# Moving a channel reorder from a DRAM round trip to TensorE, and re-spacing the work between scan units, in a two-layer hybrid decoder on eight cores

## The chip, the cores and the metric

The kernel runs on the 8 NeuronCores of one Trainium2 chip. Each core computes its own share and nothing is exchanged. The metric is device time in microseconds (us) of the slowest core. One prompt sequence of 2048 positions and 128 sample positions (16 sequences of 8) fall to each core, so every activation has NT = 2176 columns.

## The reference

Two layers, each of a token mixer and a convolutional FFN. The change lies in the mixer's branches alone. Per layer and token:

```python
proj = x @ w_in      # u 512 | gmlp u 256 | gmlp v 256 | pool 512 | 3 gates of 1024
# A: SSM, 32 groups x 16 channels, 64 complex states a group
h = scan(a * h + B u);  y = Re(C h) + D u
z = gelu(y);  y_a = z * sigmoid(z @ w_glu + b_glu)
# B: chunks of 128 positions, 4 heads
y_b = gelu(u_g) * (tril(W_s) @ LN(gelu(v)) + b_s)
# C: causal means over 2/4/8/16 positions minus the token, a map per group
y_c = (windowed_mean(p) - p) @ w_pool * scale
mix = (sum_i sigmoid(gate_i) * (y_i @ w_br_i)) @ w_o
x1 = LN(alpha*x + mix);  x_out = LN(alpha*x1 + ConvFFN(x1))
```

## The kernel before

Per layer there are stages: the branches (the stage that the change touches), a merge that multiplies gates and branch outputs (line 1263 and 1275), the output projection with LN, and the FFN. Activations lie transposed, channels on partitions; positions are cut in tiles 0 to 3 of 512 columns and tile 4 of 128 sample columns.

The SSM is computed in blocks of 8 positions. For that, u must lie with 16 channels times 8 positions on the partitions (tile U, two halves h of 1024 positions), while the projection gives 128 channels on the partitions (tile ust). Before, the reorder is a round trip: SyncE writes ust to DRAM (du) and reads it back in the other order (lines 1138 and 1143). Tables are built on VectorE at the start of each layer: XT (transposed by XTR on TensorE to Xt, the input map), CA (the output map), and from CA by KP a kernel kz, which goes through DRAM (td, traw; lines 1150 and 1155) and a copy on ScalarE (t_order, line 743) into the Toeplitz blocks Tt.

Eight scan units n = 0 to 7 (two halves of four) then run. For each, TensorE makes X(n) (line 500, 16 matmuls) into PSUM banks 4 and 5; VectorE scans it (S(n), lines 949 to 974) and writes planes; TensorE makes Y(n) (lines 516 and 521, 40 matmuls) into banks 6 and 7; ScalarE applies gelu; SyncE writes z to DRAM and reads it back for the GLU. Between Y(n) and X(n+2) TensorE works through a hand-written list, `fills[n]`: v and g projections (VP, GP, tile by tile), the pooling projection (PP), the window sums as band matrices (BAND), the pooling map (PM), the spatial mixing (MIX). All of these share PSUM banks 0 to 3, taken in a fixed ring: a product may start once the engine that evicts has emptied the bank four places back. VectorE does LN of v and MG (the gating sum, which consumes MIX) behind each S. Every engine's program is in order.

After Y(7) the GLU of half 0 (GLU(0), GLUS for the samples) is finished, and the merge starts (first product at line 1263), which waits for those sigmoids and for its first weights wf, loaded by the POOL queue.

Names for the steps: UP(t) projects u of tile t; ring order before is UP(0..4), XTR, KP, X(0), VP(0), GP(0), PP(0), then the units.

Of the kernel before, what the change touches and what calls it, by code (L numbers as in the profile page):

```python
# [11 lines left out]
ALU = mybir.AluOpType  # L12
# [82 lines left out]
def _build(nc, st):  # L95
# [51 lines left out]
    du = [[nc.dram_tensor(f"du{i}{h}", [512, 8, (128, 144)[h]], BF16, kind="Internal").ap() for h in range(2)] for i in range(L)]  # L147
# [35 lines left out]
    iot = mem("iot", [128, 128])  # L183
    spm = [mem(f"spm{l}", [128, NSP]) for l in range(L)]
# [25 lines left out]
    d_xb = [pool_sem(f"d_xb{i}") for i in range(5)]  # L210
    outs_n = [0]
# [26 lines left out]
    for l in range(L):  # L238
# [16 lines left out]
        traw = at("traw", 26112, [128, 32, 128], BF16)  # L255
# [10 lines left out]
        zf = [[at(f"zf0{q}", (59904, 64000, 51712, 55808)[q], [128, 1024]) for q in range(4)],  # L266
# [33 lines left out]
        zst = at("zst", 168448, [128, 8, 128])  # L300
        ry = at("ry", TB, [128, 1024])
# [6 lines left out]
        pi_ = at("pi", 172544, [128, 16, 9])  # L308
        gl = at("gl", 173120, [128, 2, 16])
        hpv = at("hpv", 173248, [128, 2, 16])  # L310
        ini = at("ini", 173376, [128, 2, 16])
# [6 lines left out]
        d_uw = [sem(f"d_uw{h}" + N) for h in range(2)]  # L318
        d_ur = [sem(f"d_ur{h}" + N) for h in range(2)]
# [4 lines left out]
        (ring_full, u_out, v_out, g_out, xt_out, xs_out, p_out, b_out, bias_out, k_out, mix_out, yc_out, sg_out, sgs_out) = [  # L324
            sem(nm + N) for nm in ("ring_full", "u_out", "v_out", "g_out", "xt_out", "xs_out", "p_out", "b_out", "bias_out", "k_out",
# [17 lines left out]
        first_fill = (("v", 0), ("g", 0), ("p", 0))  # L343
        fills = ((("xs", 0), ("b", 0), ("mb", 0), ("m", 0), ("v", 1), ("w", 0), ("g", 1)),
# [5 lines left out]
        def banks_of(kind, k):  # L350
# [4 lines left out]
            if kind in "pb":  # L355
                return [(kind, k, e) for e in range(4 if k < 4 else 1)]
# [1750 lines left out]
```

## Time and profile before

| | us |
|---|---|
| median of 2 runs | 2338.69 (2332.31 to 2345.07) |
| the profiled execution | 2345.86 |
| its span, slowest core (core 5) | 2344.2 |
| spans of all cores | 2314.5 to 2344.2 |
| TensorE busy | 2067.6 (88%) |
| VectorE busy | 1523.7 (65%) |
| ScalarE busy | 991.2 (42%) |

The busy share is an average over stages. In the page's row of 40 slices (58.6 us each), TensorE stands at 5, 6, 8, 5 tenths in the first four slices, which hold layer 0's branches, and at 9 in most slices of the merge and the FFN. The branches come twice: from 24 to 255 us, and from 1203 to 1419 us.

### The profile page before, as it was taken

Reading aid. Unit: us, or ns where it says so; the run is one execution under the profiler, and the core shown is the slowest. Engines: PE = TensorE matmul, PEld = TensorE weight load, DVE = VectorE, ACT = ScalarE, POOL = GpSimd, SP = SyncE. Lnnn points to the kernel's source line nnn. Section 1 sums busy time; section 2 is a strip of 40 time slices with the busy share of each in tenths; the row PEclk is TensorE's granted clock in tenths of the full one; section 3 lists DMA queues with packets and bytes.
Section 4 is the critical chain, followed back from the end, with each engine's and each line's share of the span. In section 5 each row is a group of like instructions: output and inputs, shape, how many; then the busy total and the mean of one; then the engine's idle time right before and its main releaser. Section 6 shows DMA issues by size and latency. Waiting matters only on the chain. (4 is left out here: it accounts for less than half of the span.)

```text
span 2344.2 us, 35668 instructions; the slowest of 8 cores (2314.5 to 2344.2 us)
## 1 busy us (share of the span) xinstructions
PE 2067.6 (88%) x12032; PEld 1011.0 (43%) x12032; DVE 1523.7 (65%) x2324; ACT 991.2 (42%) x1589; POOL 171.0 (7%) x216
## 2 busy tenths in 40 slices
PE   5685999999699999899648958999997999998994
PEld 2443444444344444444415533444443444444443
DVE  7366644446799999633476575444477999995344
ACT  4442332326554555333445423322375545552333
POOL 2000100002200000000110010000021000000000
PEclk9786899999799999999868959999998999999997
DMA  9603453113243322113255133621322433211122
GB/s 171 144 19 92 100 112 64 38 42 121 93 76 65 70 41 41 57 39 106 96 113 132 28 104 79 120 57 38 99 81 76 82 72 68 41 32 56 63 88 101
DMA packets 135582, 182.82 MB, mean 78 GB/s; under 512 B 44494, under 2 KB 85678, under 8 KB 133068
## 3 DMA queue, kind: packets, MB, share of 16 engines
q0 software_dynamic: 25232, 70.46, 17.7%
q1 hardware_dynamic: 110172, 110.08, 15.2%
q8 instruction: 100, 1.64, 0.3%
q14 instruction: 78, 0.64, 0.1%
HBM read 196.91 MB, written 54.51 MB: 107 GB/s over the span
## 5 line engine op out<-in xcount | busy, mean ns | idle before, releaser
L1789 PE MATMUL ps<-xb,wup 128*128 128x512 bf16 x2816 | 650.5, 392 | 31.0 <-DVE y L1875 15.7
L1875 DVE SCALAR_TENSOR_TENSOR y<-ps,spm,y 128x1023 f32<-128x1023 f32 (+1 forms) x352 | 428.2, 1274 | 25.2 <-ACT y L1826 24.8
L1789 PEld LDWEIGHTS ps<-xb,wup 128*128 128x128 bf16 x2816 | 278.8, 100 | 382.7 <-issue 123.5
L1913 PE MATMUL ps<-gb,wdn 128*128 128x512 bf16 (+1 forms) x1760 | 333.7, 353 | 13.2 <-DVE y L1875 13.2
L1288 ACT ACTIVATE th<-ps,halfb 128x512 f32<-128x512 f32 (+1 forms) x240 | 149.6, 624 | 359.6 <-PE ps L1263 358.1
L1263 PE MATMUL ps<-xb,wm 128*128 128x512 bf16 (+1 forms) x1440 | 293.5, 347 | 0.0
L1913 PEld LDWEIGHTS ps<-gb,wdn 128*128 128x128 bf16 x1760 | 159.7, 99 | 186.6 <-issue 33.7
L1300 DVE SCALAR_TENSOR_TENSOR mA<-th,ps 128x512 f32<-128x512 f32 (+1 forms) x160 | 97.2, 608 | 176.4 <-PE ps L1275 171.1
L1826 ACT ACTIVATE y<-ps,spm 128x1024 f32<-128x1024 f32 x176 | 211.4, 1216 | 0.2 <-issue 0.2
L1263 PEld LDWEIGHTS ps<-xb,wm 128*128 128x128 bf16 x1440 | 130.3, 98 | 135.9
L1801 ACT ACTIVATE y<-y 128x1024 f32<-128x1024 f32 x88 | 93.0, 1057 | 117.5 <-DVE y L1882 117.5
L1896 PE MATMUL ps<-mg,wo 128*128 128x512 bf16 (+1 forms) x640 | 124.7, 357 | 0.0
L402 PE MATMUL ps<-xb,w_first 128*128 128x512 bf16 (+1 forms) x320 | 67.7, 379 | 59.1 <-DMA w_first<-w_in 56.1
L1841 DVE TENSOR_TENSOR gb<-y,y 128x1024 bf16<-128x1024 f32 x88 | 107.8, 1226 | 9.5 <-DVE y L1882 0.5
L1263 PE MATMUL ps<-xb,wf 128*128 128x512 bf16 (+1 forms) x480 | 103.6, 361 | 10.4 <-ACT sg L788 6.3
L1667 DVE SCALAR_TENSOR_TENSOR xy<-xy,ps 128x512 f32<-128x512 f32 (+1 forms) x48 | 29.3, 619 | 119.5 <-PE ps L1913 60.9
L1300 DVE SCALAR_TENSOR_TENSOR mB<-th,ps 128x512 f32<-128x512 f32 (+1 forms) x80 | 48.6, 608 | 72.2 <-ACT th L1288 61.8
L1896 PEld LDWEIGHTS ps<-mg,wo 128*128 128x128 bf16 x640 | 58.7, 100 | 65.1 <-issue 17.4
L1824 ACT COPY csp<-ps 128x2 f32<-128x2 f32 x88 | 14.1, 160 | 160.8 <-PE ps L1789 150.9
L431 PE MATMUL ps<-w_p,xb 128*128 128x512 bf16 x272 | 72.2, 431 | 0.0
L402 PEld LDWEIGHTS ps<-xb,w_first 128*128 128x128 bf16 x320 | 30.6, 104 | 96.1 <-issue 76.8
L1263 PEld LDWEIGHTS ps<-xb,wf 128*128 128x128 bf16 x480 | 44.5, 100 | 60.6 <-issue 22.0
(289 smaller groups left out, 2498.4 us busy)
## 6 DMA issues: line engine op xcount, KB each, us to landing
wup<-w_up POOLq DMA_DIRECT2D x44, 512.0 KB, 5.2
wm<-w_m POOLq DMA_DIRECT2D x12, 1088.0 KB, 10.0
res<-xh SPq DMA_DIRECT2D x24, 512.0 KB, 2.8
xy<-res SPq DMA_DIRECT2D x24, 512.0 KB, 5.9
wdn<-w_dn POOLq DMA_DIRECT2D x22, 512.0 KB, 7.6
res<-xy SPq DMA_DIRECT2D x18, 512.0 KB, 2.8
dz<-zst SPq DMA_DIRECT2D x16, 512.0 KB, 3.3
zf<-dz SPq DMA_DIRECT2D x16, 512.0 KB, 5.3
```

Source lines behind the costliest of these rows:

```text
L402: i = pe.matmul(b[:, 0:n], w[:, k, j0:j0 + 128], xb[:, k, c0:c0 + n], start=k == 0, stop=k == KC - 1)
L431: i = pe.matmul(b, xb[:, k, cb:cb + 128], w_p[:, k], start=k == 0, stop=k == KC - 1)
L1263: x = pe.matmul(bank(2 * loc % 8)[:, 0:n], w[:, 8 * br + k, :], xb[:, k, c0:c0 + n], start=k == 0, stop=k == KC - 1)
L1288: A.ok(act.activation(th[g % 4][:, 0:n], bank(2 * loc % 8)[:, 0:n], AF.Tanh, bias=halfb[l][:, 8 + br * 8 + dc:9 + br * 8 + dc], scale=0.5) ...
L1300: V.ok(dve.scalar_tensor_tensor(b if i == 0 else a, th[g % 4][:, 0:n], 1.0, bank((6 * s + 2 * i + 1) % 8)[:, 0:n], ALU.add, ALU.mult), mul ...
L1789: x = pe.matmul(slot(nn)[:, 512 * hf:512 * hf + 512], w[:, k, j, :], xb[:, k, c0:c0 + 512], start=k == 0, stop=k == KC - 1)
L1801: A.ok(act.activation(g, g, AF.Gelu_apprx_tanh), gelu_done)
L1826: A.ok(act.activation(yv[set_of[(kind, p)]][j][:], slot(use + j)[:], AF.Identity, bias=sp_[:, SP_CB + ch:SP_CB + ch + 1], scale=taps(ch)[2 ...
L1841: V.ok(dve.tensor_tensor(gb[:, phys(p), c0:c0 + (128 if kind == "S" else 1024)], a, b, ALU.mult), mult_done)
L1875: tok[j] = V.ok(dve.scalar_tensor_tensor(y, slot(use + j)[:, 0:1024 - sh], taps(ch)[2 - sh], y, ALU.mult, ALU.add), tap_done if sh == 2 el ...
L1896: x = pe.matmul(pb, wo[:, k, dc * 128:(dc + 1) * 128], mg[:, k, c0:c0 + n], start=k == 0, stop=k == KC - 1)
L1913: x = pe.matmul(pb, wdn[:, k, dc * 128:(dc + 1) * 128], gb[:, phys(k), c0:c0 + n], start=k == 0, stop=k == NPAIR - 1)
```

## The change

It has three parts. (1) The round trip over du goes; REORDER(h) multiplies ust by shifted slices of a 0/1 matrix, shuf, on TensorE, and ScalarE copies the results to U. (2) PP works by blocks of 128 positions and is spread over all units; YS (the samples' Y) goes through the ring and has a buffer of its own. (3) MIX(n) and MG(n) move into unit n+1, and the gate projection GP(n) with them. The order of the table work on VectorE changes too, traw moves to ust's place, and reads of z move.

```diff
+    G.ok(pool.memset(shuf[:], 1.0))
+    G.own()
+    for i in range(4):
+        rows = shuf[32 * i:32 * i + 32]
+        G.ok(pool.affine_select(rows, rows, [[128, 2], [1, 136]], ALU.is_equal, 0.0, base=-7, channel_multiplier=-8), shuf_done)
...
+        fills = ((("mb", 0), ("g", 0), ("xs", 0), ("p", 0), ("p", 1), ("v", 1)),
+                 (("p", 2), ("p", 3), ("b", 0), ("w", 0), ("g", 1), ("v", 2)),
...
+                 (("ys", 0), ("p", 10), ("p", 11), ("p", 12), ("g", 4)),
+                 (("b", 2), ("p", 13), ("p", 14), ("w", 2)),
+                 (("p", 15), ("p", 16), ("b", 3), ("w", 3)),
+                 (("b", 4), ("w", 4), ("l", 0)))
...
+            def REORDER(h):
+                pe.wait_ge(u_out, (8, 16, 20)[h])
+                pe.wait_ge(shuf_done, 4)
+                src, n0, n = ust[min(h, 1)], (0, 0, 128)[h], (128, 128, 16)[h]
+                for e in range(2):
+                    if h < 2:
+                        b = [free("uu", h, 4 * e + i4).rearrange("p (q k) -> p q k", q=4) for i4 in range(4)]
...
+                    for t in range(8):
+                        for i4 in range(4):
+                            r = slice(32 * i4, 32 * i4 + 32)
+                            i = pe.matmul(b[i4], shuf[r, e, 7 - t:135 - t], src[r, :, t, n0:n0 + n], start=t == 0, stop=t == 7)
...
-            for ti in range(5):
-                UP(ti)
+            UP(0)
+            UP(1)
+            UP(2)
+            REORDER(0)
+            KP()
+            UP(3)
             XTR()
-            KP()
             X(0)
+            UP(4)
+            REORDER(1)
+            REORDER(2)
...
             for n in range(8):
                 if n < 7:
                     X(n + 1)
+                if 0 < n < 6:
+                    MIX(n - 1)
                 Y(n)
...
-            u_write(0)
-            u_read(0)
-            u_write(1)
             sp.wait_ge(k_out, 1)
...
+                if n == 6:
+                    filled(sp, "p", 16, 0)
+                    z_read(0, 2)
+                    z_read(0, 3)
```

On TensorE the start of a layer reads as follows in the kernel before (w_first is the weight of u, XT, cb and bbz are tables; each row is a line, its operands, its shape and its count).

```order
L402 MATMUL ps<-xb,w_first 128x512 x128
L402 MATMUL ps<-xb,w_first 128x128 x32
L475 MATMUL ps<-ident,XT_84 128x128 x32
L548 MATMUL ps<-cb_0_88,bbz_87 32x16 x2
L550 MATMUL ps<-CA_130,bbz_87 32x112 x2
...
L500 MATMUL ps<-U_0_133,Xt_131 64x128 x16
L418 MATMUL ps<-w_g_92,xb 128x256 x32
L402 MATMUL ps<-xb,w_g_92 128x512 x16
L431 MATMUL ps<-w_p_93,xb 128x512 x32
L500 MATMUL ps<-U_0_133,Xt_131 64x128 x16
```

The same place in the changed kernel, up to X(1):

```order
L416 MATMUL ps<-xb,w_first 128x512 x96
L460 MATMUL ps<-ust_0_81,shuf 128x512 x64
L574 MATMUL ps<-cb_0_95,bbz_94 32x16 x2
L576 MATMUL ps<-CA_137,bbz_94 32x112 x2
...
L416 MATMUL ps<-xb,w_first 128x512 x32
L505 MATMUL ps<-ident,XT_91 128x128 x32
L529 MATMUL ps<-U_0_140,Xt_138 64x128 x16
L416 MATMUL ps<-xb,w_first 128x128 x32
L460 MATMUL ps<-ust_0_82,shuf 128x512 x64
L460 MATMUL ps<-ust_0_82,shuf 128x64 x64
L432 MATMUL ps<-w_g_99,xb 128x256 x32
L529 MATMUL ps<-U_0_140,Xt_138 64x128 x16
```

REORDER (L460) stands behind three tiles of UP and behind the last one; KP has moved ahead of XTR; GP(0) and PP(0) no longer stand ahead of X(1).

On ScalarE, the changed kernel copies Tt ahead of the copies of U's second half (each row waits for what its bracket names: d_tr are the four reads of traw).

```order
L748 CAST Xt_138<-ps 128x512 [waits ring_full_0] x8
L715 CAST ust_0_82<-ps 128x8x16 [waits ring_full_0] x4
L725 COPY magu_0_134<-mag_0_158 128x4x127 [waits magz_0,mag8_done_0]
L725 COPY magu_0_135<-mag_0_158 128x4x127 [waits magz_0,mag8_done_0]
L778 COPY Tt_136<-traw_92 128x1024 [waits XT_done_0,d_tr0_0]
L778 COPY Tt_136<-traw_92 128x1024 [waits d_tr1_0]
L778 COPY Tt_136<-traw_92 128x1024 [waits d_tr2_0]
L778 COPY Tt_136<-traw_92 128x1024 [waits d_tr3_0]
L764 CAST U_0_141<-ps 128x4x128 [waits ring_full_0] x8
L767 CAST U_0_141<-ps 128x2x4x16 [waits ring_full_0] x4
L734 ACTIVATE vg_98<-ps 128x512 [waits ring_full_0] x2
```

Before, the copies of v and g of tile 0 stood ahead of the copy of Tt, and U was not written by ScalarE at all.

On VectorE, unit 1 in the changed kernel (from the last row of its scan to the next scan; t and yb are MG's tiles, vnb the normalised v):

```order
L1010 TENSOR_TENSOR planes_150<-tB_145,St_115 128x4x127
L1020 BN_STATS st_0_129<-vg_98 128x6 x4
L1023 BN_AGGR mv_130<-st_0_129 128x2 x4
L168 TENSOR_SCALAR ve_131<-mv_130 128x4
L1054 SCALAR_TENSOR_TENSOR t_0_146<-ps,spm_48,bct_126 128x512
L1058 TENSOR_TENSOR yb_89<-t_0_146,ug_97 128x512
L1054 SCALAR_TENSOR_TENSOR t_0_147<-ps,spm_48,bct_126 128x512
L1058 TENSOR_TENSOR yb_89<-t_0_147,ug_97 128x512
L1036 TENSOR_SCALAR vnb_119<-vg_98,mv_130,rs_132 128x256 x4
L985 TENSOR_TENSOR tA_144<-ps,Ct_114 128x1024
```

Before, vnb stood ahead of MG's four rows, and those consumed the mixing of the same tile; now they consume the mixing of the tile before and stand between ve and vnb.

## Rows read from the trace of the kernel before

**Rows 1.** Busy time by stage; the second line names the columns.

```profile
core 5: us, PE busy (x) PEld busy (x) DVE busy (x) ACT busy (x) POOL busy (x), PEclk, DMA share, GB/s
24.00:255.00 231.00, 171.28 (x1504) 95.44 (x1504) 145.71 (x224) 90.70 (x154) 18.49 (x20) 0.78 0.51 107
255.00:1202.00 947.00, 866.51 (x4512) 411.51 (x4512) 611.94 (x934) 401.99 (x639) 74.35 (x92) 0.93 0.30 71
1202.00:1418.00 216.00, 167.63 (x1504) 93.42 (x1504) 151.37 (x227) 92.11 (x154) 18.27 (x20) 0.81 0.42 98
```

**Rows 2.** Timeline, TensorE, layer 0: start, length in us; in brackets the idle time before.

```profile
24.17 33.15 PE L402 MATMUL ps<-xb,w_first 128*128 128x512 bf16 x160 [24.17 <-DMA w_first<-w_in]
...
76.99 1.07 PE L500 MATMUL ps<-U,Xt 128*64 128x128 bf16 x16 [14.41 <-DMA U<-du]
...
98.09 0.27 PE L516 MATMUL ps<-U,Tt 128*128 128x128 bf16 x2 [2.73 <-ACT Tt L743]
```

**Rows 3.** Timeline, ScalarE: u of tile 2 (both layers), Toeplitz copies of layer 0.

```profile
48.72 0.59 ACT L686 CAST ust<-ps 128x512 bf16<-128x512 f32 x1 [1.14 <-PE ps L402]
...
95.93 7.81 ACT L743 COPY Tt<-traw 128x1024 bf16<-128x1024 bf16 x4 [8.37 <-DMA traw<-td]
...
1230.84 0.59 ACT L686 CAST ust<-ps 128x512 bf16<-128x512 f32 x1 [1.14 <-PE ps L402]
```

**Rows 4.** Timeline, SyncE's queue: writes and reads of the Toeplitz blocks, both layers.

```profile
70.11 14.10 SPq L1150 DMA_DIRECT2D td<-kz  x8
...
86.40 9.19 SPq L1155 DMA_DIRECT2D traw<-td  x4
...
1246.81 4.38 SPq L1150 DMA_DIRECT2D td<-kz  x8
...
1253.25 7.92 SPq L1155 DMA_DIRECT2D traw<-td  x4
```

**Rows 5.** Timeline, TensorE, layer 1: X(0) and the first product of the merge.

```profile
1245.48 0.64 PE L500 MATMUL ps<-U,Xt 128*64 128x128 bf16 x16
...
1418.87 2.84 PE L1263 MATMUL ps<-xb,wf 128*128 128x512 bf16 x8 [3.16 <-ACT sg L788]
```

**Rows 6.** Timeline, TensorE, layer 0: Y(2), the pooling projection after it, Y(5).

```profile
147.99 0.27 PE L516 MATMUL ps<-U,Tt 128*128 128x128 bf16 x2 [2.09 <-DVE planes L974]
...
150.36 8.52 PE L431 MATMUL ps<-w_p,xb 128*128 128x512 bf16 x32
...
223.40 0.37 PE L516 MATMUL ps<-U,Tt 128*128 128x128 bf16 x2 [5.96 <-DVE planes L974]
```

**Rows 7.** Timeline, VectorE, layer 0: a table product, then unit 2 and what follows.

```profile
36.25 2.28 DVE L893 TENSOR_TENSOR big<-bb,pi 128x2048 f32<-128x2048 f32 x1
...
138.82 1.23 DVE L949 TENSOR_TENSOR tA<-ps,Ct 128x1024 f32<-128x1024 f32 x1
...
147.84 1.41 DVE L984 BATCH_NORM_STATS2 st<-vg 128x6 f32<-128x256 f32 x4
...
151.40 1.38 DVE L1000 TENSOR_SCALAR vnb<-vg,mv,rs 128x256 bf16<-128x256 f32 x4 [1.39 <-POOL rs L1110]
159.48 0.75 DVE L1018 SCALAR_TENSOR_TENSOR t<-ps,spm,bct 128x512 f32<-128x512 f32 x1 [6.70 <-PE ps L563]
...
162.78 1.23 DVE L949 TENSOR_TENSOR tA<-ps,Ct 128x1024 f32<-128x1024 f32 x1
```

**Rows 8.** Timeline, TensorE, layer 0: the sample states' X products.

```profile
104.47 1.88 PE L485 MATMUL ps<-U,Xt 128*64 128x16 bf16 x64 [3.21 <-ACT xtk L733]
```

**Rows 9.** Timeline, TensorE, layer 0: start of the merge, and GLU(1).

```profile
255.15 3.06 PE L1263 MATMUL ps<-xb,wf 128*128 128x512 bf16 x8 [3.16 <-ACT sg L788]
...
286.88 7.07 PE L589 MATMUL ps<-zb,wglu 128*128 128x512 bf16 x32
295.96 2.92 PE L1263 MATMUL ps<-xb,wf 128*128 128x512 bf16 x8 [2.01 <-ACT sg L780]
```

**Rows 10.** Transfers of the merge's first weights (tile wf), layer 0.

```profile
DMA to landing us min/median/max: 10.3/11.2/12.1
```

More of the change, by code:

```diff
@@ L183, in _build @@
     iot = mem("iot", [128, 128])
+    shuf = mem("shuf", [128, 2, 136], BF16)
     spm = [mem(f"spm{l}", [128, NSP]) for l in range(L)]
@@ L265, in _build @@
         zb = [at("zb0", 43520, [128, 4, 1024], BF16), at("zb1", 164352, [128, 4, 1024], BF16)]
-        zf = [[at(f"zf0{q}", (59904, 64000, 51712, 55808)[q], [128, 1024]) for q in range(4)],
+        zf = [[at(f"zf0{q}", 51712 + 4096 * q, [128, 1024]) for q in range(4)],
               [at(f"zf1{q}", 95744 + 4096 * q, [128, 1024]) for q in range(4)]]
@@ L623, in pe_branches @@
                         XS()
+                    elif kind == "ys":
+                        YS()
                     elif kind == "mb":
@@ L627, in pe_branches @@
                         BAND(k)
-                    elif kind == "m":
-                        MIX(k)
                     elif kind == "v":
@@ L638, in pe_branches @@
                     elif kind == "l":
-                        GLU(0, range(4 * k, 4 * k + 4))
-                        if k:
-                            GLUS()
+                        GLU(0, range(8))
+                        GLUS()
             for s in range(4):
@@ L796, in act_branches @@
             rotation(1)
-            for ti in range(1, 5):
-                u_evict(ti)
+            u_evict(1)
+            u_evict(2)
+            uu_evict(0)
+            u_evict(3)
             xt_evict()
+            u_evict(4)
             magu_fill(0)
             magu_fill(1)
+            t_order()
+            uu_evict(1)
+            uu_evict(2)
             gelus_v(0)
-            gelus_g(0)
-            t_order()
-            p_evict(0)
             for n in range(8):
                 gelu_y(n)
-                if n == 4:
-                    gelu_ys()
                 if n < 6:
@@ L822, in act_branches @@
                         pm_evict(k)
-                    elif kind == "l" and n == 6:
-                        tanhs(0, range(2))
-            tanhs(0, range(2, 8))
+                    elif kind == "ys":
+                        gelu_ys()
+            tanhs(0, range(8))
             tanhs_s()
@@ L1067, in dve_branches @@
                 if n == 0:
-                    sample_states()
+                    gate_bias()
+                if 0 < n < 6:
+                    MG(n - 1)
                 if n <= 4:
```

199 lines of the change are left out of this document (96 added, 103 removed), and 6 rows, old and new, of the table fills.

## The prediction, on record before the changed kernel ran

> **What bounds the kernel now.** I read the busy time by stage first, then the timelines of each engine inside the stage that the change touches. The branches take 231 us in layer 0 and 216 us in layer 1, with TensorE busy for 171 and 168 us of them at a granted clock of 0.78 and 0.81; the stage after them runs at 0.93 and is not touched [rows 1]. So at most some 60 and 48 us of idle TensorE time, plus what a fuller engine gains in clock, are to be had. The timeline shows where it idles. In layer 0 it waits 14.41 us for U to come back from DRAM, then for the copy of Tt [rows 2], whose reads SyncE could only issue at 86.40 us, behind 14.10 us of td writes [rows 4]. In units 1 to 3 each Y waits about 2.1 us for the scan [rows 6], because VectorE stands 6.70 us waiting for MIX and only then does MG and the next scan [rows 7]. In units 5 and 6 the list is empty and Y waits 5.96 us [rows 6]. The merge starts at 255.15 us and at 1418.87 us [rows 5, 9]. These two moments carry the result: all behind them stays as it is.
>
> **The start of a layer.** I count from A, the end of the last copy of u's tile 2: 48.72 + 0.59 = 49.3 us in layer 0 and 1231.4 us in layer 1 [rows 3]. UP(0..2) is as before up to there.
>
> The unknown price is REORDER(h): two rounds (e) of 32 matmuls of 512 columns, each over a quarter of the array's rows. A full 128x512 matmul takes 7.07/32 = 0.221 us [rows 9], so without any overlap of the four row groups a round takes 7.1 us, with full overlap 1.8. The nearest row is X(n), which uses the halves of the columns: 16 matmuls of 128 columns in 0.64 us are 40 ns each [rows 5]; Y(2), on whole columns, took 40 matmuls in 150.36 - 147.99 = 2.37 us, 59 ns each [rows 6]. Two groups thus give 1.5 of 2, three quarters of the ideal. Four groups at the same yield give 3: a round of 2.4 us. Against it speaks that Y's planes products use row halves and show no gain at all over a full matmul, though each brings weights of its own for only 128 columns.
>
> The Trainium skill (page TensorE: Matmul & The Clock Gate, section Part 3: Packing small matmuls) gives 3.07 times for four row tiles with 512 columns; by that a round would be 2.3 us and the sum would hardly move.
>
> Between rounds TensorE waits for ScalarE, since a round takes all four banks of the ring: four copies of 0.59 us, started 0.5 apart, 2.2 us. The steps from A:
> - round 2.4, copies 2.2, round 2.4, first copy 0.7: KP starts at A + 7.7.
> - KP and XTR together took 76.99 - 14.41 - (24.17 + 33.15) = 5.3 us [rows 2]; between them now stand kz (1.2) and, since VectorE's order puts the second half of XT behind kz, three products of 2.3 (6.9) [rows 7]. UP(3), 32 x 0.221 = 7.1 us, is hidden under those. With 0.5 of hand-offs X(0) starts at A + 21.6: 70.9 us instead of 76.99, and 1253.0 us instead of 1245.48 [rows 2, 5].
> - kz is ready at A + 10.9. The td writes took 14.10 us in layer 0, beside du traffic, and 4.38 in layer 1; I take 4.4 in both since du is gone. Reads follow 2.1 later for 7.9 [rows 4], and with 5 us of landing the last is in by A + 29.
> - ScalarE reaches the copies of Tt after X(0), UP(4) (32 small matmuls, 1.9), and 2.2 of small copies, at A + 25.7, and needs 7.81 [rows 3]: A + 33.5. The copies of REORDER(1)'s first round stand behind them. This is the new wait: TensorE has done that round at A + 27 and idles 7 us. Queued behind it are the second round, REORDER(2), VP(0) and Y(0).
> - Then copies 2.2, round 2.4, copies 2.2; REORDER(2), 64 matmuls of 64 columns, 1.9 by 64 XS matmuls in 1.88 us [rows 8] or 3.8 by 59 ns each, I take 2.6; bank 0.5; VP(0), 32 matmuls of 256 columns, 3.5 at full clock and 7 at half, I take 4.5. VP(0) ends at A + 48, which I call T: 97.3 us and 1279.4 us.
>
> The POOL queue's five shuf operations stand ahead of the loads of xb tiles 1 to 4 and of the copy on VectorE that the tables need. That costs some 2 us on VectorE and nothing in time, covered by VectorE's wait for KP; without the cover it would be 2 us once.
>
> **The units, from T.** TensorE does X(1), Y(0), MIXB, GP(0) and XS in 9 us, and the end of the sample states on VectorE waits for XS: S(1) starts at T + 10. From there VectorE needs per unit S 9.0, LN 2.2 (151.40 - 1.39 - 147.84), MG 3.3 (162.78 - 159.48) and the last LN step 1.5: 16.0 [rows 7], without the 6.70 and 1.39 us of waits, because MIX is early and MG covers POOL's square root. Before, a unit took 162.78 - 138.82 = 24.0 us. Units 1 to 3 are 48; unit 4 about 17 (short LN, small state work); unit 5 with the short MG 11; units 6 and 7, S with its start values alone, 9.7 each. Y(7) adds 2.4: T + 107.8. TensorE has in unit 1, at 0.221 us a full matmul, two PP 3.5, GP 3.5, VP 3.5, with X, MIX and Y 3.5 [rows 5, 6] and BAND and PM some 2.9: 16.9, in units 2 to 4 between 14.7 and 16; it is nearly as full as VectorE. PP is 8.52 us for a tile now although 32 x 0.221 is 7.1 [rows 6, 9], the rest being half clock after the wait. For such losses I add 3: Y(7) ends at T + 111.
>
> **The tail.** BAND(4), PM(4): 2. GLU(0) now runs in one piece, paced by the sigmoids as GLU(1) is, 295.96 - 286.88 = 9.1 [rows 9], and 1.4 for the samples: T + 123.5. The first wf load stands on POOL behind the bank of PM(4): T + 113 + 0.6 + 11.2 [rows 10], T + 125. I take T + 125: the merge starts at 222.3 us instead of 255.15 and at 1404.4 instead of 1418.87. That is 32.8 + 14.5 = 47.3 us. The span of 2344.2 us becomes 2297 and the run of 2345.86 becomes 2298.6; the median of the two runs shown is 7.2 us lower, so the same step gives 2338.69 - 47.3 = 2291.4, say 2292.
>
> ScalarE's copies in front of the second round are a cost of their own: 2.2 us against a round of 2.4.
>
> The Trainium skill (page TensorEngine Tiling (Array Packing), section PSUM Bottleneck) warns that after a 4x gain on TensorE the evacuation of PSUM may become the limit; the trace's 0.59 us a copy agrees, and the sum has it.
>
> **Rivals.**
> - *Fewer losses than I put in.* TensorE stays at full clock: REORDER(2) and VP(0) save 1.7 us, the 3 us of losses go, and wf comes 2 earlier: 6.7 us a layer, 2279. For it: with no wait the pace is 0.221 throughout. Against it: both engines are near full, and each small wait shows on the other.
> - *Row groups don't overlap.* A round is 7.1. Three of the four rounds of a layer are on the path, 4.7 more each: 14 a layer, 2320. For it: Y's row halves. Against it: X's column halves.
> - *The Toeplitz trip in layer 0 stays slow*, 14.1 and 9.2 us because loads still fill the queues: 11 us, 2303. Against it: over 4 MB of du traffic are gone.
> - *TensorE becomes the bound of the units.* If half-clock stretches stay as in PP's 8.52 (1.4 a unit) and in Y and VP likewise (some 2.6 a unit in all), five units give 13 a layer: 2318.
> - *Slower than before.* Rounds without overlap and at the half clock (1.2 instead of 2.4 GHz), since each follows a wait: 32 x 0.442 = 14.1 us, 11.7 more on three rounds, 35 a layer, 70: 2362. It decides from a round of about 10.3 us on (47.3 / 6 = 7.9 above 2.4). For it: the clock of 0.78. Against it: the waits inside REORDER(0) are only some 2 us, after 20 us of dense work.
>
> **Numbers.** The forecast has 0.46; fewer losses 0.19; no overlap 0.12; slow trip 0.08; TensorE bound 0.12; slower 0.03. About 2% is what a measurement of this kernel can tell from no change; that is 2292, so the forecast lies on the line and half of it counts on each side: faster 0.42, within 2% 0.55, slower 0.03. The range holds fewer losses with some room below and goes up to the two rivals near 2320: 2272 to 2322.
>
> **What would show it.** X(0) near 71 and 1253 us; rounds of L460 of 2.4 us (7 would be the second rival); ScalarE's Tt copies ending near 83 and 1265 us, with an idle TensorE of about 7 us before; S(1) to S(4) starting 16 us apart with no wait for MIX; Y(7) ending near 208 and 1390; the merge at 222 and 1404. I am wrong if td takes 14 us again, if a unit takes 18 us or more, or if the merge waits longer than 2 us for wf.

## The result and the profile after

The changed kernel took 2336.6 us in the median, beside 2348.8 us of the kernel before on the same chip: a ratio of 0.9951, with a 95% interval of 0.9935 to 0.9968. That is a gain of 11.5 us of 2338.7, where 47 were forecast, and 2% was not reached. Counted from the 2338.69 us that the forecast started from it gives 2327 us, above the range of 2272 to 2322. In some executions the cores of one die run at a lower clock; such runs are left out of all ratios, and where the profiled execution is one of them, as e_front's is, its span is left out of the table below.

The page of the changed kernel (core 5, as before), beside the span of 2344.2 us before:

```profile
span 2335.4 us, 36548 instructions; the slowest of 8 cores (2298.3 to 2335.4 us)
...
PE 2076.7 (89%) x12416; PEld 1014.4 (43%) x12416; DVE 1527.2 (65%) x2324; ACT 1008.0 (43%) x1629; POOL 173.5 (7%) x221
...
L1290 PE MATMUL ps<-xb,wf 128*128 128x512 bf16 (+1 forms) x480 | 107.1, 370 | 20.4 <-DMA wf<-w_m 16.3
```

The last line is new: over both layers the merge's first products waited 16.3 us for their weights, which they did not before.

Busy time by stage, columns as in [rows 1]; each branch stage is cut here from its first UP product to its merge:

```profile
25.80:235.40 209.60, 168.42 (x1696) 94.07 (x1696) 146.13 (x229) 100.57 (x175) 13.84 (x15) 0.89 0.49 94
...
1179.40:1406.20 226.80, 172.52 (x1696) 95.53 (x1696) 153.18 (x234) 103.16 (x178) 15.64 (x15) 0.86 0.36 73
```

From the first UP product to the merge the kernel before took 255.15 - 24.17 = 231.0 us in layer 0 and 1418.87 - 1202.75 = 216.1 us in layer 1 on this core. So on this core layer 0 became 21 us shorter and layer 1 became 11 us *longer*; the medians over all cores, in the table further down, are 12.1 shorter and 4.1 longer. The granted clock rose, to 0.89 and 0.86 [rows 1], and TensorE's busy time hardly changed.

TensorE in layer 0 (start, length; in brackets the idle time before), to be laid beside [rows 2, 6]:

```profile
50.68 1.91 PE L460 MATMUL ps<-ust,shuf 32*128 32x512 bf16 x32 [0.82 <-ACT ust L715]
54.85 2.50 PE L460 MATMUL ps<-ust,shuf 32*128 32x512 bf16 x32 [2.26 <-ACT U L764]
...
73.52 1.07 PE L529 MATMUL ps<-U,Xt 128*64 128x128 bf16 x16 [1.68 <-ACT Xt L748]
...
77.92 1.91 PE L460 MATMUL ps<-ust,shuf 32*128 32x512 bf16 x32 [0.50 <-ACT ust L715]
88.64 3.60 PE L460 MATMUL ps<-ust,shuf 32*128 32x512 bf16 x32 [8.82 <-ACT U L764]
94.50 1.04 PE L460 MATMUL ps<-ust,shuf 32*128 32x64 bf16 x64 [2.25 <-ACT U L764]
96.01 5.79 PE L432 MATMUL ps<-w_g,xb 128*128 128x256 bf16 x32 [0.47 <-ACT U L767]
...
235.45 3.57 PE L1290 MATMUL ps<-xb,wf 128*128 128x512 bf16 x8 [5.80 <-DMA wf<-w_m]
```

The 14.41 us for U [rows 2] are gone. In their place stand a wait of 8.82 us in the middle of REORDER(1) and waits of about 2.25 us for each set of four copies. T, the end of VP(0), is 101.7 us. The same places in layer 1:

```profile
1236.25 0.64 PE L529 MATMUL ps<-U,Xt 128*64 128x128 bf16 x16 [1.68 <-ACT Xt L748]
...
1240.74 1.91 PE L460 MATMUL ps<-ust,shuf 32*128 32x512 bf16 x32 [0.50 <-ACT ust L715]
1251.47 3.19 PE L460 MATMUL ps<-ust,shuf 32*128 32x512 bf16 x32 [8.82 <-ACT U L764]
1256.93 0.68 PE L460 MATMUL ps<-ust,shuf 32*128 32x64 bf16 x64 [2.27 <-ACT U L764]
1258.13 5.01 PE L432 MATMUL ps<-w_g,xb 128*128 128x256 bf16 x32 [0.52 <-ACT U L767]
```

VectorE in layer 0: LN(0) and the start of S(1), then the start of S(2), LN(2) and the start of S(3). The rows between are as in [rows 7], but the wait for MIX is gone and two others stand there:

```profile
102.66 1.41 DVE L1020 BATCH_NORM_STATS2 st<-vg 128x6 f32<-128x256 f32 x4 [19.04 <-ACT vg L734]
...
111.00 1.23 DVE L985 TENSOR_TENSOR tA<-ps,Ct 128x1024 f32<-128x1024 f32 x1
...
127.13 1.23 DVE L985 TENSOR_TENSOR tA<-ps,Ct 128x1024 f32<-128x1024 f32 x1
...
141.18 1.41 DVE L1020 BATCH_NORM_STATS2 st<-vg 128x6 f32<-128x256 f32 x4 [5.13 <-ACT vg L734]
...
148.25 1.23 DVE L985 TENSOR_TENSOR tA<-ps,Ct 128x1024 f32<-128x1024 f32 x1
```

The first wait is for the gelu of v(0). Its projection VP(0) stands behind REORDER(1) and REORDER(2) on TensorE, and its gelu behind their copies on ScalarE. From the end of this wait VectorE runs through to S(1); XS, on TensorE, is done 0.6 us before VectorE reads its result. The cores' median of this first wait is 18.2 us in layer 0 and 18.9 in layer 1; in the kernel before there is no such wait. S(1) began at 111.00 us, so unit 1 took 16.1 us, as forecast, and unit 2, with the wait for v(2), took 21.1. In layer 1 that second wait is 6.98 us on this core; the cores' medians are 5.1 and 3.8.

The merge's first weights, on POOL's queue, the four reads of z on SyncE's queue beside them, and the time from issue to landing (tile wf, layer 0, core 5), against [rows 10]:

```profile
221.03 0.61 POOL L1158 DMA_DIRECT2D wf<-w_m  x1
221.63 0.54 POOL L1161 DMA_DIRECT2D wf<-w_m  x1
```

```profile
219.65 4.15 SPq L1190 DMA_DIRECT2D zf<-dz  x4
```

```profile
DMA to landing us min/median/max: 14.1/17.8/21.5
```

The smallest of the three figures is the first load, the largest the second. Before, the two loads were issued 8.3 us apart and the reads of z were spread over units. Now the units end so close together that six transfers go out within 4.5 us.

### The profile page after: what moved, and what is told of

The parts are those of the page before. It is cut to its first block and busy times, and to the rows that moved or that the text cites. A ratio compares the mean times of both kernels' runs of the same rounds, so it can differ in the third digit from the quotient of the medians.

```text
span 2335.4 us, 36548 instructions; the slowest of 8 cores (2298.3 to 2335.4 us)
## 1 busy us (share of the span) xinstructions
PE 2076.7 (89%) x12416; PEld 1014.4 (43%) x12416; DVE 1527.2 (65%) x2324; ACT 1008.0 (43%) x1629; POOL 173.5 (7%) x221
## 3 DMA queue, kind: packets, MB, share of 16 engines
q1 hardware_dynamic: 103900, 101.17, 14.6%
## 5 line engine op out<-in xcount | busy, mean ns | idle before, releaser
L1290 PE MATMUL ps<-xb,wf 128*128 128x512 bf16 (+1 forms) x480 | 107.1, 370 | 20.4 <-DMA wf<-w_m 16.3
L1327 DVE SCALAR_TENSOR_TENSOR mB<-th,ps 128x512 f32<-128x512 f32 (+1 forms) x80 | 48.7, 608 | 85.7 <-ACT th L1315 62.1
L1923 PEld LDWEIGHTS ps<-mg,wo 128*128 128x128 bf16 x640 | 59.0, 100 | 65.8 <-issue 20.9
L1851 ACT COPY csp<-ps 128x2 f32<-128x2 f32 x88 | 14.1, 160 | 160.5 <-PE ps L1816 150.3
```

Source lines behind the costliest of these rows:

```text
L1290: x = pe.matmul(bank(2 * loc % 8)[:, 0:n], w[:, 8 * br + k, :], xb[:, k, c0:c0 + n], start=k == 0, stop=k == KC - 1)
L1327: V.ok(dve.scalar_tensor_tensor(b if i == 0 else a, th[g % 4][:, 0:n], 1.0, bank((6 * s + 2 * i + 1) % 8)[:, 0:n], ALU.add, ALU.mult), mul ...
L1923: x = pe.matmul(pb, wo[:, k, dc * 128:(dc + 1) * 128], mg[:, k, c0:c0 + n], start=k == 0, stop=k == KC - 1)
```

## The experiments

The intervals of the single ratios reach up to 2% to either side, too wide for a few microseconds. So I read each run's trace core by core. The table has medians over the eight cores of the profiled execution, in us from the start of the first UP product of a layer to the start of X(0), of the first state product of Y(1) (L548 or its like) and of the merge; and the median of the eight spans. The changed kernel taken twice shows how far such medians repeat: within about 1 us by stage and 4 in the span. Layer 1 needs more care. Ten of these runs have the same work ahead of A (the end of the last copy of u's tile 2, as in the prediction), and yet A lies between 28.8 and 32.0 us after the first UP product there, in layer 0 between 25.3 and 25.8. So a difference of up to 3 us between two runs in layer 1 can be older than the edit, and where it matters I count from A.

| run | layer 0: X(0) | Y(1) | merge | layer 1: X(0) | Y(1) | merge | span |
|---|---|---|---|---|---|---|---|
| before | 52.0 | 95.8 | 226.5 | 43.1 | 86.4 | 216.0 | 2326 |
| changed | 48.4 | 94.3 | 214.4 | 54.9 | 101.5 | 220.1 | 2313 |
| r_after (changed again) | 48.7 | 95.0 | 215.2 | 54.9 | 101.2 | 219.3 | 2309 |
| e_units | 52.0 | 90.5 | 208.5 | 43.8 | 80.6 | 194.8 | 2281 |
| e_tables | 49.6 | 90.1 | 210.3 | 46.4 | 89.1 | 206.4 | 2292 |
| e_front | 48.1 | 107.5 | 239.3 | 52.5 | 110.9 | 243.1 | – |
| e_t_late | 48.8 | 91.0 | 211.3 | 53.3 | 97.1 | 221.0 | 2307 |
| e_t_v | 49.4 | 94.6 | 215.9 | 54.7 | 99.9 | 221.4 | 2310 |
| e_xt_first | 47.5 | 94.3 | 213.6 | 51.0 | 96.8 | 216.5 | 2304 |
| e_order2 | 47.7 | 90.6 | 212.1 | 52.2 | 95.5 | 215.9 | 2303 |
| e_v_early | 48.9 | 95.3 | 212.5 | 55.3 | 101.6 | 214.2 | 2303 |
| e_wf_early | 48.3 | 95.6 | 208.9 | 53.6 | 100.7 | 217.1 | 2311 |
| e_zr_gate | 48.8 | 95.3 | 210.3 | 53.6 | 100.6 | 218.5 | 2299 |
| e_serial | 55.2 | 105.9 | 225.8 | 59.9 | 110.3 | 227.4 | 2328 |
| e_best | 53.0 | 91.2 | 200.8 | 43.2 | 80.9 | 187.6 | 2258 |

### The tail: e_wf_early and e_zr_gate

```
             for q in range(4):
+                if q == 2:
+                    pool.wait_ge(x_full, 8)
+                    filled(pool, "ys", 1, 0)
+                    pool.dma_start(out=wf[0][:], in_=w_m[l, 0])...
                 pool.wait_ge(d_zr[0][q], 16)
...
-            pool.wait_ge(x_full, 8)
-            filled(pool, "ys", 1, 0)
-            pool.dma_start(out=wf[0][:], in_=w_m[l, 0])...
```

> The changed kernel with the load of the merge's first weights (wf 0) issued on POOL ahead of the casts of z quarters 2 and 3, as soon as X(7) has been copied, instead of behind all of them. In the changed kernel it is issued at 221.03 and 1388.64 us, lands 14 and 17 us later, and the merge waits 5.80 and 10.54 us for it. Theory A (the load goes out too late and is slow, and nothing else holds the merge): it goes out at about 208 and 1376 us, lands by 228 and 1396; then the sigmoids of GLU(0), done at about 231.7 and 1398.5 us, release the merge: 3.7 and 7.8 us earlier, 11.5 in all, span about 2324, ratio to the kernel before about 0.990. Rival B (early issue only moves it among the writes and reads of z, which then delay the casts and the units): the merge starts where it did, within 2 us, ratio 0.995.

Measured: ratio 0.9912 (0.9846 to 0.9977). In layer 0 the slowest core, 3, issued the load at 204.69 us, and no core's merge waits for the weights any more, but all of them for the sigmoids (TensorE, core 3):

```profile
234.15 1.89 PE L1291 MATMUL ps<-xb,wf 128*128 128x512 bf16 x8 [2.05 <-ACT sg L823]
```

From the end of Y(7) to the merge the cores' median falls from 19.4 to 14.9 us and from 18.4 to 13.4. Theory A holds in mechanism, and nearly in size: 4.5 and 5.0 us, 9.5 found where 11.5 were expected from the slowest core's waits. The merge itself comes 5.5 us sooner in layer 0 but only 3.0 in layer 1, where this profile's units take 103.0 us instead of 100.2 from Y(1) to the end of Y(7); the granted clock of that stage was 0.83 in it and 0.86 in the changed kernel's (medians).

```
                     sp.wait_ge(yb_done, 10)
+                    sp.wait_ge(d_wf[0], 16 * (l + 1))
                     z_read(1, 1)
```

> The changed kernel with SyncE's four reads of the second half of z held until the first merge weights (wf 0) have landed. It tells what makes that load take 14 to 17 us here where it took 10 to 12 in the kernel before. Theory A (the four reads share the DMA engines with it): it lands in 11 to 12 us, the merge starts 3 to 5 us earlier in each layer (232 and 1401), while the casts of z's second half come some 10 us later, behind the merge's start; span about 2328. Rival B (the second weight load, issued 0.6 us behind, is what shares): it lands in 14 to 17 us as before, and the time is the same or a little longer.

Measured: ratio 0.9858 (0.9730 to 0.9986). With the reads of z held back the loads land like this (tile wf, layer 0, core 7):

```profile
DMA to landing us min/median/max: 11.0/14.5/18.0
```

Over the eight cores the first load takes 9.9 to 11.4 us in layer 0 and 9.1 to 12.3 in layer 1 beside the other wf load alone; with the four reads beside it as well, in the changed kernel, 12.3 to 17.2 and 12.8 to 17.3 (medians 15.4 and 14.8). The distance from Y(7) to the merge falls to 14.6 and 14.1 us. So it is the reads that slow the load, theory A; with the second weight load beside it 11 us is still near the 10.3 to 12.1 us of [rows 10]. The merge came 4.1 us sooner in layer 0, as expected, and 1.6 in layer 1, where the units were again longer (103.8 us) at a granted clock of 0.83.

### The start of a layer: e_units, e_front, e_tables

e_units undoes the first half of the change and keeps the second. Beside the lines shown, the order of the tables on VectorE, of the copies on ScalarE and of the loads on POOL goes back to that of the kernel before:

```
-            UP(0)
-            UP(1)
-            UP(2)
-            REORDER(0)
-            KP()
-            UP(3)
-            XTR()
-            X(0)
-            UP(4)
-            REORDER(1)
-            REORDER(2)
+            for ti in range(5):
+                UP(ti)
+            XTR()
+            KP()
+            X(0)
...
+            u_write(0)
+            u_read(0)
+            u_write(1)
             sp.wait_ge(k_out, 1)
```

> The changed kernel with only the second half of the change: units, pooling blocks, late mixing and the tail as changed, but u goes through DRAM (du) again, with the order of tables, projections and loads at the start of a layer of the kernel before. From the medians over the eight cores of the two profiles: from the first UP product to Y(1) 95.8 and 86.4 us before (94.3 and 101.5 changed), from Y(1) to the merge 130.7 and 129.6 us before (120.1 and 118.6 changed). Theory A (the two halves add up: the units bring 11 us a layer, and the new start of a layer costs 12 to 15 us in layer 1 and brings 1.5 in layer 0): the merge starts 215.9 and 205.0 us after the first UP product; 21 us faster than before, ratio 0.991, and about 11 us faster than the changed kernel. Rival B (the late mixing lives on the U that is there early; with the DRAM trip it loses its 11 us a layer): ratio 1.000.

Measured: ratio 0.984 (0.9628 to 1.0052, from few runs); every core's span lies between 2268.2 and 2283.3 us, where those of the changed kernel's two profiles lie between 2298.3 and 2335.4. The merge comes 18.0 and 21.2 us sooner than before, against 10.6 and 11.0 expected, and 5.9 and 25.3 us sooner than in the changed kernel. Of the 18.0 and 21.2 us, 5.3 and 5.8 are there at Y(1) already, which the expectation had left out. The second half of the change alone is worth more than the whole. TensorE waits as long as ever at that start (core 3, layer 0, then core 1, layer 1):

```profile
76.83 1.07 PE L508 MATMUL ps<-U,Xt 128*64 128x128 bf16 x16 [15.05 <-DMA U<-du]
```

```profile
1226.47 0.37 PE L522 MATMUL ps<-U,Tt 128*128 128x128 bf16 x2 [12.34 <-ACT Tt L744]
```

and still gets to Y(1) earlier than in the changed kernel, by 3.8 and 20.9 us. So the length of those waits does not measure what the trip costs.

e_front is the opposite half: the kernel before with the changed start.

```
-            for ti in range(5):
-                UP(ti)
-            XTR()
-            KP()
-            X(0)
+            UP(0)
+            UP(1)
+            UP(2)
+            REORDER(0)
+            KP()
...
```

> The kernel before with only the first half of the change: u reordered on TensorE, with the changed order at the start of a layer (tables, REORDER, KP, XTR, X(0), copies of Tt, loads); units, mixing, pooling and tail as before. Theory A (halves add up): Y(1) at 94.3 and 101.5 us after the first UP product, then 130.7 and 129.6 us to the merge: 225 and 231 us, against 226.5 and 216.0 before. That is 1.5 us gained in layer 0 and 12 to 15 lost in layer 1: 10 us slower than before, ratio 1.004. Theory of the prediction (the start gains 6 to 11 us at S(1) in layer 0 and is about even in layer 1): ratio 0.996.

Measured: ratio 1.0251 (1.0124 to 1.0378). It is slower by 12.8 us in layer 0 and 27.1 in layer 1, more than theory A: the halves don't add. The granted clock of its branch stages, 0.83 and 0.81 in the cores' median, is near that of the kernel before (0.81 and 0.82), so the clock is not the main reason. Units that mix in the same unit have g(0) and p(0) ahead of Y(0), and these now stand behind REORDER(1) too: Y(0) comes at 87.7 and 91.4 us, 11.5 and 8.0 later than in the changed kernel, and Y(1) 11.7 and 24.5 us later than before.

e_tables is e_units with the changed order of tables, KP, XTR and UP, but no REORDER (UP(4) stands ahead of X(0) here, behind it in the changed kernel):

```
-            for ti in range(5):
-                UP(ti)
-            XTR()
-            KP()
+            UP(0)
+            UP(1)
+            UP(2)
+            KP()
+            UP(3)
+            XTR()
+            UP(4)
             X(0)
```

> The version with u through DRAM and the changed units (208.5 and 194.8 us from the first UP product to the merge; Y(1) at 90.5 and 80.6), but with the changed order of the tables on VectorE and of KP, UP(3), XTR and UP(4) on TensorE. It leaves REORDER and its copies as the only difference to the changed kernel (Y(1) at 94.3 and 101.5, merge at 214.4 and 220.1). Theory A (REORDER's rounds and their copies, in one chain on TensorE and ScalarE, are what the new start costs in layer 1): Y(1) at 81 to 86 us in layer 1, merge at 200 us or less. Theory B (the order of the tables costs it: the second half of XT stands behind kz, and X(0) behind both): Y(1) at 92 us or more in layer 1, merge at 208 us or more. In layer 0 both expect 88 to 92 and 206 to 211 us.

Measured: ratio 0.989 (0.9867 to 0.9912). Y(1) at 89.1 us in layer 1 lies between the theories. From e_units to the changed kernel the merge of layer 1 loses 25.3 us: 11.6 with the order, 13.7 with REORDER. In layer 0 it is 1.8 and 4.1.

Two more things differ in these steps. In e_tables, as in the changed kernel, POOL waits for the last copy of Tt ahead of two loads and of LN's square root (tile rs); in e_units it does not. VectorE feels it (core 5, layer 0):

```profile
100.98 1.38 DVE L1002 TENSOR_SCALAR vnb<-vg,mv,rs 128x256 bf16<-128x256 f32 x4 [4.05 <-POOL rs L1112]
```

This wait is 4.0 to 4.1 us on every core in both layers, and 0.1 in e_units, so up to 4 of the 11.6 us may be POOL's order and not that of the tables. And the copies of Tt stand behind the gelu of v(0) in e_tables, ahead of it in the changed kernel. That does not carry the 13.7 us: e_t_v below has REORDER and the copies behind the gelu, with the merge at 215.9 and 221.4 us.

### Which wait at the start: e_t_late, e_t_v, e_xt_first, e_order2

```
-            t_order()
             uu_evict(1)
             uu_evict(2)
+            t_order()
             gelus_v(0)
```

> The changed kernel with ScalarE's four copies of Tt (7.86 us) behind the copies of REORDER(1) and REORDER(2) instead of ahead of them, so that TensorE's wait of 8.82 us for them goes. Theory A (this wait is on the path and its length comes off): T, the end of VP(0), comes 8.8 us earlier in each layer and so does the merge: up to 17 us, ratio 0.988. Theory B (ScalarE's work is the path here, and its order changes little): the copies of Tt now stand ahead of the gelu of v(0), which starts at about 98.5 instead of 99.7 us, so units start 1.2 us earlier a layer and the time falls by about 2 us, ratio 0.994. I hold B.

Measured: ratio 0.986 (0.9685 to 1.0036). TensorE on core 5 in layer 0:

```profile
81.06 2.68 PE L460 MATMUL ps<-ust,shuf 32*128 32x512 bf16 x32 [2.26 <-ACT U L764]
```

The wait of 8.82 us is 2.26, and Y(0) comes 8 us earlier in both layers, as theory A said. Y(1) comes only 3.3 and 4.4 earlier (3.5 in both layers when counted from A), and the merge 3.1 earlier in layer 0 and 0.9 later in layer 1: the 2.2 us in all that theory B expected. The wait, which the forecast put at 7 us of the path, was some 3.5 of it. VectorE still waits for v(0), 14.8 and 15.3 us instead of 18.2 and 18.9.

```
-            t_order()
             uu_evict(1)
             uu_evict(2)
             gelus_v(0)
+            t_order()
```

> As the run before, but the gelu of v(0) too goes ahead of the copies of Tt, so that neither TensorE's wait of 8.82 us nor VectorE's wait of 19.04 us for v(0) has the 7.86 us of copies in it. Theory B (ScalarE's order is the path): v(0) is there at about 97 instead of 102 us, Y(0) starts when the first copy of Tt is done, at about 99.5, S(1) 3 to 5 us earlier in each layer: 8 us in all, ratio 0.992. Rival (VectorE and TensorE are not held by the start, the units are bound later on by TensorE): S(1) comes earlier but Y(7) does not, ratio 0.995.

Measured: ratio 0.9925 (0.9851 to 0.9999); the merge at 215.9 and 221.4 us, nothing gained. Expected were 3 to 5 us of S(1) a layer; Y(1) moved by 0 and 1.6. The gelu of v(0) did start 7.4 and 8.5 us earlier, but VectorE then waits for the square root of LN(0) on POOL, which stands behind the copies of Tt (core 5, layer 0; 5.3 and 5.2 us in the cores' median, 0.6 in the changed kernel):

```profile
105.61 1.38 DVE L1036 TENSOR_SCALAR vnb<-vg,mv,rs 128x256 bf16<-128x256 f32 x4 [4.79 <-POOL rs L1147]
```

Neither theory had this third engine in the chain.

```
-            k_rows()
             table_part(XT[:, 1], ...)
+            k_rows()
```

> The changed kernel with the second half of the table XT computed ahead of the rows of kz on VectorE, in the time in which VectorE waits for KP anyway (8.22 us in layer 0, 10.67 in layer 1). Theory A (the order of these two alone makes X(0) late, and X(0) decides the start): XTR and X(0) come 6 to 7 us earlier in both layers, and Y(1) with them: ratio 0.990. Theory B (X(0) decides nothing, because ScalarE's copies of Tt wait for the DRAM trip of kz, which lands at 78.5 us and 1239.7 us): X(0) comes 6 to 7 us earlier, TensorE's wait of 8.8 us for the copies grows by as much in layer 0, Y(1) comes at most 2 us earlier: ratio 0.994.

Measured: ratio 0.9896 (0.9776 to 1.0017). X(0) moved by 0.9 and 3.9 us, not 6 to 7: UP(3), 7.1 us, stands ahead of XTR anyway and hides most of what VectorE gave back. Y(1) moved by 0 in layer 0 and 4.7 in layer 1, the merge by 0.8 and 3.6. Neither theory had this. The gain in layer 1 is mostly not the edit's: A came 3.0 us earlier in this run, ahead of the place where the edit can act. Counted from A, X(0) moved by 0.9 and 0.4 us and the merge by 0.2 and 0.5.

Both edits in one kernel:

```
-            t_order()
             uu_evict(1)
             uu_evict(2)
+            t_order()
...
-            k_rows()
             table_part(XT[:, 1], ...)
+            k_rows()
```

> The changed kernel with both orders at the start of a layer changed at once: the second half of XT ahead of kz's rows on VectorE, and ScalarE's copies of Tt behind those of REORDER(1) and REORDER(2). Alone the first brought X(0) 1 and 4 us earlier and the merge 1 and 4 us; the second brought Y(0) 8 us and Y(1) 3 and 4 us earlier, the merge 3 us in layer 0 and nothing in layer 1. Theory A (these two waits are what the new start costs against the DRAM trip, whose first UP product to Y(1) takes 90.5 and 80.6 us against 94.3 and 101.5): together Y(1) at 90 and 93 us, the merge at 210 and 212 us. Theory B (the rounds and copies themselves are the cost: six rounds of matmuls with four copies each in a row on ScalarE and TensorE, which the DRAM trip does not have): Y(1) stays above 90 in layer 0 and above 95 us in layer 1.

Measured: ratio 0.9934 (0.9911 to 0.9957), Y(1) at 90.6 and 95.5 us, the merge at 212.1 and 215.9. Theory B: with both waits taken out, layer 1 still needs 15 us more to Y(1) than e_units. VectorE still waits 14.9 and 15.2 us for the gelu of v(0), and 0.1 in e_units. No run moved VP(0) ahead of REORDER(1), so how much of the price is REORDER itself and how much its place ahead of VP(0) stays open.

### The units: e_v_early

```
-                 (("p", 2), ("p", 3), ("b", 0), ("w", 0), ("g", 1), ("v", 2)),
+                 (("p", 2), ("p", 3), ("b", 0), ("w", 0), ("v", 2), ("g", 1)),
...
```

> The changed kernel with the v projection ahead of the gate projection in units 1 to 3 (it is last there now). In the changed kernel VectorE's LN(2) waits 5.13 us for the gelu of v(2), and unit 2 takes 21.1 and 23.0 us from scan to scan where units 1 take 16.1. Theory A (the place of v in the list does it): that wait goes, units 2 and 3 take 17 to 18 us, Y(7) ends 4 to 6 us earlier in each layer, ratio 0.991. Rival B (TensorE is simply full in these units: 1.38 + BAND, PM and the rest at partly half clock): the wait moves to MG or to Y, the distance from Y(1) to Y(7) stays within 2 us of 100.7 and 99.7, ratio 0.995.

Measured: ratio 0.990 (0.9777 to 1.0022). VectorE, the slowest core, layer 0:

```profile
134.06 1.22 DVE L999 TENSOR_TENSOR_SCAN tB<-magu,tA 128x512 f32<-128x512 f32 x1 [0.17 <-DVE tA L990]
...
139.47 1.40 DVE L1020 BATCH_NORM_STATS2 st<-vg 128x6 f32<-128x256 f32 x4 [0.41 <-ACT vg L734]
...
151.76 1.23 DVE L999 TENSOR_TENSOR_SCAN tB<-magu,tA 128x512 f32<-128x512 f32 x1 [0.17 <-DVE tA L990]
```

The wait of 5.13 us is 0.41, and unit 2 takes 17.7 us from scan to scan instead of 21.1; in the cores' medians the wait falls from 5.1 to 1.8 us and from 3.8 to 0.5. From Y(1) to the end of Y(7) the medians fall from 100.7 to 98.2 and from 100.2 to 95.5 us, and the merge comes 1.9 and 5.9 us sooner. That is theory A in layer 1; in layer 0 the 2.5 us are little above the 2 that rival B allowed.

### The price of a round: e_serial

```
-                    for t in range(8):
-                        for i4 in range(4):
+                    for i4 in range(4):
+                        for t in range(8):
```

> The changed kernel with the loops of REORDER exchanged: eight products of one row group in a row, then the next group's, instead of one of each of the four groups in turn; the same 32 matmuls and the same sums. Theory A (a round of 32 takes 1.91 us, 60 ns a matmul of 512 columns, because neighbours in the queue stand on different row groups and run side by side): a round now takes about 7.1 us, 32 x 0.221, and Y(1) comes 10 to 15 us later. Rival B (a matmul on a quarter of the rows is short in itself): a round stays at 1.9 us.

Measured in one execution of 2333.2 us. TensorE, layer 0:

```profile
50.20 6.93 PE L460 MATMUL ps<-ust,shuf 32*128 32x512 bf16 x32 [0.82 <-ACT ust L715]
57.95 8.65 PE L460 MATMUL ps<-ust,shuf 32*128 32x512 bf16 x32 [0.82 <-ACT U L764]
```

The same 32 matmuls take 6.93 us instead of 1.91. Theory A: the 1.91 us come from running side by side, which neighbours on the same row group do not. The edit also makes neighbours add into the same PSUM bank, where before each of four stood in a bank of its own; this run does not tell the two apart. Y(1) comes 11.6 and 8.8 us later. The *no overlap* rival would have been real with this loop order.

### A version from the parts: e_best

It is e_units with the edits of e_v_early and e_wf_early:

```
-                 ... ("w", 0), ("g", 1), ("v", 2)),
+                 ... ("w", 0), ("v", 2), ("g", 1)),
...
             for q in range(4):
+                if q == 2:
+                    pool.wait_ge(x_full, 8)
+                    filled(pool, "ys", 1, 0)
+                    pool.dma_start(out=wf[0][:], in_=w_m[l, 0])...
```

> A version put together from what the runs so far showed: the second half of the change (units, pooling blocks, late mixing, tail) with u through DRAM as in the kernel before, the v projection ahead of the gate projection in units 1 to 3, and the load of the first merge weights ahead of the casts of z quarters 2 and 3. Theory (the three don't overlap): the run with the old start of a layer has 208.5 and 194.8 us from the first UP product to the merge (medians over the cores); the order of v brought 2 and 6 us on the changed kernel, the early load 4 and 5.5. So about 202 and 184 us, spans of undisturbed cores 2281 - 17 = 2264 us, ratio 0.977. Rival (the waits replace each other: what v brings is taken by the sigmoids and by MG): 206 and 191 us, spans of 2275, ratio 0.982.

Measured: 2265.7 us in the median, ratio 0.9754 (0.9732 to 0.9777), beside 0.9975 (0.9952 to 0.9999) for the changed kernel on the same chip. All cores lie together:

```profile
die 0 (median of its cores): 2257.7 us, clock 0.949
die 1 (median of its cores): 2258.1 us, clock 0.949
```

The merge is at 200.8 and 187.6 us; against e_units that is 7.7 and 7.2 us, of about 6 and 11 expected. It beats both kernels, the one before by some 57 us.

The changed kernel once more, with no edit:

> The changed kernel once more, unchanged, so that the other runs of this call stand beside it on the same chip. Both theories: spans of undisturbed cores about 2307 us, ratio to the kernel before 0.995, within 0.003.

Measured: 0.9975, a little nearer to no change than the first measurement.

## Why the prediction was wrong

I go by the medians of the table and give the forecast from the first UP product (24.2 and 1202.8 us).

- **Row groups overlap: right.** 2.4 us a round were put in; at full clock it is 1.91, in the rounds behind a wait 2.5 to 3.6. e_serial shows that the loop order makes it. Against 6.93 us that is a factor of 3.6. The Trainium skill (page TensorE: Matmul & The Clock Gate, section Part 3: Packing small matmuls) gives 3.07 for four row tiles; the trace is above it.
- **td short without the du traffic: right** (6.86 and 4.42 us of writes against 14.10 [rows 4]). **The new wait for ScalarE: right**, 8.82 us instead of 7, but e_t_late shows that only 3.5 us of it reach Y(1).
- **X(0) and Y(1): missed by 2.0 and 5.6 us.** Y(1) was forecast at T + 10 + 9.2, 92.3 and 95.9 us after the first UP product, and came at 94.3 and 101.5. The sentence that UP(0..2) is as before up to A took A from one core: it came 0.7 and 3.1 us later. From A to X(0) it took 22.7 and 23.1 us instead of 21.6, with a second round at the half clock and a wait for the copies of Xt; from X(0) to Y(1) 0.3 and 1.0 more than forecast. S(1) came at T + 9.3 on core 5, where T + 10 was forecast. Two chains from the end of VP(0) meet there within 0.6 us: the one over XS, which the sum had, and the one over the gelu of v(0) and LN(0), which it had not.
- **The units: the largest miss.** From Y(1) to the end of Y(7) I had 91.8 us (T + 111 less T + 19.2); it is 100.7 and 100.2, so 8.9 and 8.4 more. The step that failed is "from there VectorE needs 16.0 us per unit": it counted VectorE's own work and left out that LN(n) waits for v(n), which the list has last. e_v_early gives back 2.5 and 4.7 of it. From scan to scan (cores' medians, layer 0 and 1) unit 2 takes 21.1 and 19.8 us instead of 16, unit 3 takes 18.6 in both, because the small products for the start values of the second half stand there (2.2 us on VectorE) and not in unit 4, where the forecast had them and which takes 15.3 instead of 17; unit 5 takes 11.9 and 14.3 instead of 11, unit 6 11.4 and 11.1 instead of 9.7. The 3 us put in for losses are used up between S(7) and the end of Y(7), 15.4 and 15.3 us.
- **The tail: mis-sized.** The term "0.6 + 11.2" for the load of wf took the transfer's time from a place where it ran nearly alone. It became 12.3 to 17.3 us, 15.4 and 14.8 in the median, since a shorter run of units pushes SyncE's four reads into the same moment (e_zr_gate); and the load went out 3.2 us behind Y(7), not 2. From Y(7) to the merge 14 us were forecast, 19.4 and 18.4 came: 5.4 and 4.4 missed. With the load out of the way the sigmoids hold the merge, at 14.9 and 13.4 us (e_wf_early) where the forecast had 12.5. The bounds that I had named, a wait of over 2 us for wf and a unit of 18 us or more, were passed in both layers.

Together 2.0 + 8.9 + 5.4 + 5.6 + 8.4 + 4.4 = 34.7 us, which leaves 12.6 of the 47.3. But the 47.3 were counted from core 5, whose layer 0 took 231.0 us where the cores' median is 226.5; against the medians 12.1 us are gained in layer 0 and 4.1 lost in layer 1, 8.0 in all. The measured ratio gives 11.5 us, and the median span of cores 0 to 3, which were granted 0.93 before and 0.94 after, fell by 10.4 (2317.6 to 2307.2). The clock did not spoil it: it was granted more, as hoped.

No term of the sum shows the deeper fault. I took it that the gain came from both halves and never worked out the second alone. TensorE's waits of 14.41 us for U and for Tt looked like the price of the trip through DRAM. But in them the trip, ScalarE's copies and VectorE's tables run at the same time, and Y(1) depends on the last of them. The changed kernel shows it: measured from the first UP product, the copies of Tt end 15.2 us sooner than before in layer 0 (61.2 against 76.4 us), and Y(0) still comes 4.0 us later. REORDER removes the transfer and puts in its place five rounds with their copies, on the two engines that everything else at the start needs: from 1212.3 to 1221.0 us and from 1240.7 to 1258.1 us TensorE does little else. In layer 0, where loads and td writes slow the trip, this costs 4 us; in layer 1, where the trip is short, 14, and the changed order around it 12 more, up to 4 of them POOL's. The trace shows it as VectorE's wait for v(0), whose projection VP(0) stands behind REORDER: 18.2 and 18.9 us in the changed kernel, 9.1 to 15.3 in the two runs that only moved ScalarE's copies, and 0.1 in e_units, in e_tables and in the kernel before. In e_units VectorE waits 9.9 and 8.6 us for a product behind Y(0) instead, and so for the copies of Tt. The forecast of layer 1 itself had Y(1) come about 10 us later than before, and that should have raised the question.

The Trainium skill (page TensorEngine Tiling (Array Packing), section PSUM Bottleneck) warns that after packing the evacuation of PSUM can be what limits. The trace agrees: four copies hold TensorE 2.25 us after a round of 1.91.

Of the rivals, *TensorE becomes the bound of the units* came nearest in size, 13 us a layer against 8 to 9. Its mechanism, half-clock stretches on TensorE, was not separated from the place of v in the list; e_v_early, which only moves v, takes back 2.5 of 8.9 and 4.7 of 8.4 us.

What stays open: why the units of layer 1 take about 3 us longer from Y(1) to the end of Y(7) with the new start (100.2) than in e_units (97.4). It lies in unit 2 (19.8 against 18.1 us) and unit 5 (14.3 against 12.5). The granted clock differs (core 0 of the changed kernel, then core 1 of e_units, over about the same part of the units), but no run here separates it:

```profile
1245.00:1345.00 100.00, 86.75 (x961) 52.94 (x962) 75.20 (x151) 38.37 (x71) 4.62 (x5) 0.87 0.12 33
```

```profile
1245.00:1345.00 100.00, 85.40 (x930) 50.74 (x931) 81.49 (x154) 45.29 (x84) 9.15 (x8) 0.93 0.25 64
```

## What to carry to other kernels

Forecast each half of a change alone as well as the whole, and from the median of the cores, not from the slowest one; where one half makes a marked moment later, as here in layer 1, ask what the other half would do without it. An idle engine at a round trip is not the price of the trip: follow all chains that meet at the next common point, and replace a transfer by engine work only where that engine and the one that empties its banks are free. And when a stage gets shorter, look at which transfers at its end fall together, since their landing times from the longer stage no longer hold.

## What the runs showed of the hardware

Four row groups of TensorE run almost fully side by side when neighbours in the queue alternate between groups (60 ns for each 512-column matmul, 32 in 1.91 us), each into a bank of its own, and not at all when each group's products stand in a row in one bank (6.93 us). A load of 1.1 MB that lands 9 to 12 us after its issue needs 12 to 17 us when four reads of z are issued around it.
